# The order of the products inside a piece of weights: K tile by K tile over four output tiles

## The edit

The first and the last piece of each block, joined last pieces (`tail`) and the block "f" keep the old order. For every other piece, the step of the first output tile does the products of all four tiles, with the K tile in the outer loop and the output tile in the inner one; the steps of the other three tiles have no products left. Their side work stays at its step numbers. The signal that the piece was read is still given once, behind its last product.

```diff
+            def unit_step(blk, u):
+                slot, width = split_no[u] % SPLIT, len(blk.tiles) * P
+                t_.wait_ge(lo_split, split_no[u] + 1)
+                for i, kt in enumerate(blk.kts[u - blk.units[0]]):
+                    wait_operand(blk, kt)
+                    for x, tile in enumerate(blk.tiles):
+                        bank = bank_of(tile)
+                        cols = "pair" if blk.stage == "conv" and tile.j[0] == "gate_b" else blk.cols
+                        a_hi, a_lo, a_both = moving(blk, cols, kt)
+                        at = i * width + x * P
+                        wh, wl = w_hi[:, slot, at:at + P], w_lo[:, slot, at:at + P]
+                        if cols == "pair":
+                            t_.e.matmul(bank[:, 0:SEQ], wl, a_hi, start=False, stop=False, skip_group_check=True)
+                            mm = t_.e.matmul(bank[:, :], wh, a_both, start=False, stop=False, skip_group_check=True)
+                        else:
+                            to = bank[:, 0:a_hi.shape[-1]]
+                            t_.e.matmul(to, wh, a_hi, start=False, stop=False, skip_group_check=True)
+                            t_.e.matmul(to, wh, a_lo, start=False, stop=False, skip_group_check=True)
+                            mm = t_.e.matmul(to, wl, a_hi, start=False, stop=False, skip_group_check=True)
+                mm.then_inc(unit_read)
...
-                        product_step(blk, units, x)
+                        if units[0] in (blk.units[0], blk.units[-1]) or len(units) > 1 or blk.stage == "f":
+                            product_step(blk, units, x)
+                        elif x == 0:
+                            unit_step(blk, units[0])
```

## What the kernel has to compute

```python
z = h @ w_in                                    # first block: q, k, v, convolution gates
y = concat([attn, conv]); y @ w_out
(silu(h @ w_gate) * (h @ w_up)) @ w_down
...
h = x @ w_in[layer]                             # second block: q, k, v, pool input, gates
a @ w_branch_attn, p @ w_branch_pool, m @ w_out
f(h @ w_ff1) @ w_ff2
```

## Where the time went without the edit

| | |
|---|---|
| time, median of 3 | 2526.17 us (2525.10 to 2526.18) |
| the profiled execution: its own time / its span | 2526.3 us / 2524.5 us |
| TensorE matmuls | 2476.4 us busy, 98% of the span |
| TensorE weight loads | 2225.1 us, 88% |
| VectorE / ScalarE / GpSimd | 65% / 46% / 11% |
| DMA of weights | 56.3% of the DMA engines' time |
| chain that ended last | TensorE 93%, VectorE 4%, ScalarE 1%, issue 1% |

### One profiled run, no edit

The page is one execution under the profiler, slowest core; times in us unless marked ns, Lnnn a source line. Parts: engine busy times, 40 slices in busy tenths (PEclk is TensorE's granted clock), DMA queues, the critical chain, the costliest instruction groups (busy, mean ns, idle before and its releaser), DMA issues.

```text
span 2524.5 us, 38027 instructions
## 1 busy us (share of the span) xinstructions
PE 2476.4 (98%) x15546; PEld 2225.1 (88%) x15546; DVE 1648.6 (65%) x2557; ACT 1169.7 (46%) x1643; POOL 282.5 (11%) x303
## 2 busy tenths in 40 slices
PE   7999999999999999999999999999999999999996
PEld 7998888888888888888888888888998999999985
DVE  6545567666666666667666756668875665765776
ACT  5444445544443443445554544544543443443443
POOL 2001111000000000001220202024100110100133
PEclk9999999999999999999999999999999999999998
DMA  5554345566656666566555466565556566566552
GB/s 195 189 166 130 123 150 176 189 193 188 186 190 185 191 191 186 183 191 197 184 185 158 144 209 190 183 189 180 170 193 188 184 185 188 171 198 187 179 179 93
DMA packets 125758, 450.22 MB, mean 178 GB/s; under 512 B 13840, under 2 KB 16400, under 8 KB 125584
## 3 DMA queue, kind: packets, MB, share of 16 engines
q1 hardware_dynamic: 125584, 447.80, 56.3%
HBM read 445.65 MB, written 2.10 MB: 177 GB/s over the span
## 4 chain that ended last, share of the span: by engine, by line
PE 93%; DVE 4%; ACT 1%; issue 1%; DMA 0%; POOL 0%; SPq 0%; ACTq 0%; POOLq 0%; DVEq 0%
PE out_bank L525 43%; PE out_bank L524 22%; PE out_bank L528 7%; PE out_bank L529 7%; PE out_bank L530 7%; PE out_bank L521 3%; PE out_bank L522 2%; DVE w_lo L1086 1%; ACT w_hi L731 1%; PE side_bank L600 0%; DMA raw<-in_w_in 0%; PE side_bank L599 0%; PE out_bank L547 0%; PE side_bank L638 0%; DVE work L1103 0%
## 5 line engine op out<-in xcount | busy, mean ns | idle before, releaser
L1086 DVE TENSOR_TENSOR w_lo<-raw,w_hi 128x1024 fp32r<-128x1024 f32 x842 | 1046.6, 1249 | 633.1 <-ACT w_hi L731 632.2
L731 ACT CAST w_hi<-raw 128x1024 fp32r<-128x1024 f32 x842 | 877.5, 1048 | 952.8 <-PE out_bank L525 757.6
L525 PE MATMUL out_bank<-a_op,w_hi 128*128 128x512 f32 x3720 | 1316.8, 395 | 0.0
L524 PE MATMUL out_bank<-a_op,w_lo 128*128 128x256 f32 x3720 | 1046.3, 281 | 0.8 <-DVE w_lo L1086 0.8
L525 PEld LDWEIGHTS out_bank<-a_op,w_hi 128*128 128x128 f32 x3720 | 699.1, 188 | 150.2
L524 PEld LDWEIGHTS out_bank<-a_op,w_lo 128*128 128x128 f32 x3720 | 699.5, 188 | 13.0 <-DVE w_lo L1086 2.1
L525 PE MATMUL out_bank<-b_op,w_hi 128*128 128x512 f32 x1104 | 392.7, 396 | 0.0
L524 PE MATMUL out_bank<-b_op,w_lo 128*128 128x256 f32 x1104 | 309.3, 280 | 0.0
L529 PE MATMUL out_bank<-b_op,w_hi 128*128 128x258 f32 x1024 | 291.8, 285 | 0.0
L528 PE MATMUL out_bank<-b_op,w_hi 128*128 128x258 f32 x1024 | 290.1, 283 | 0.2 <-DVE w_lo L1086 0.2
L530 PE MATMUL out_bank<-b_op,w_lo 128*128 128x258 f32 x1024 | 287.9, 281 | 0.0
(11 more groups left out here) (248 smaller groups left out, 1930.5 us busy)
## 6 DMA issues: line engine op xcount, KB each, us to landing
raw<-in_w_ff SPq DMA_DIRECT2D x256, 512.0 KB, 4.2
raw<-in_w_in SPq DMA_DIRECT2D x224, 512.0 KB, 3.6
raw<-in_w_gu SPq DMA_DIRECT2D x176, 512.0 KB, 4.2
raw<-in_w_down SPq DMA_DIRECT2D x88, 512.0 KB, 4.2
raw<-in_w_out SPq DMA_DIRECT2D x64, 512.0 KB, 4.2
raw<-in_w_ba SPq DMA_DIRECT2D x16, 512.0 KB, 3.7
raw<-in_w_bp SPq DMA_DIRECT2D x16, 512.0 KB, 4.0
h<-in_tokens SPq DMA_DIRECT2D x8, 272.0 KB, 8.4
```

Of the source, the lines that this page charges most:

```text
L524: t_.e.matmul(bank[:, 0:SEQ], wl, a_hi, start=False, stop=False, skip_group_check=True)
L525: mm = t_.e.matmul(bank[:, :], wh, a_both, start=False, stop=stop, skip_group_check=True)
L731: a.e.copy(w_hi[:, m % SPLIT, :], raw[:, u % RAW, :]).then_inc(hi_split)
L1086: v_.e.tensor_tensor(w_lo[:, m % SPLIT, :], raw[:, u % RAW, :], w_hi[:, m % SPLIT, :].bitcast(F32), ALU.subtract).then_inc(lo_split)
```

## Timing with the edit

About level: a run takes 0.22% less time than it did.

| | before | changed |
|---|---|---|
| median of 20 runs | 2526.23 us (2524.45 to 2528.01) | 2520.85 us (2518.94 to 2522.29) |
| ratio | | 0.9978, 95% interval 0.9972 to 0.9985 |
| span of the profiled execution | 2524.5 us | 2517.8 us |

The change made the kernel 5.4 us faster, 0.2%; the forecast was 2529 us and a range that began at 2519.

The account below looks back on a forecast made before the run. TensorE was taken to bound the kernel, busy 98% of the span where the change acts. 2526 + 6 (stalls) - 2 (fewer switches) = 2530, taken as 2529 us since the sums don't fall beside the probabilities everywhere; range 2519 to 2540.

Parts of the forecast that it names:

- More bank changes bring nothing, at most 7 us: Pair products on TensorE: starts 0.35 us apart whether the bank changes or not; 0 us, at most about 2,400 handovers of 0.003 us.
- About 6 us of new stalls: Convolution stretch: losing the products between squares' sums and turned probabilities costs 0.6 to 0.8 us for each of 8 heads.
- Waits for that release: TensorE waiting for VectorE's L1227 to free the side bank for the turned probabilities' second half; 2.5 us in 4 places before.
- About 2 us back from fewer changes between products and side work: After side work a product starts its successor 0.20 us later, not 0.12; some 30 of these 0.08 us go.
- its rival: Handovers within a bank cost 0.003 us or more and side work is covered: 2519 us; faster overall had chance 0.15.

## Afterwards

### Why the prediction was wrong

The prediction was 2529 us, with 2519 to 2540 as its range and only 0.15 for faster; the kernel went from 2526.2 to 2520.9 us, faster by 0.2%.

**The main cause.** At 341 us, in the last convolution block, TensorE waited 2.23 us for diagonals that VectorE builds for the group norm, and just behind that wait its granted clock was 0.50 for 3.4 us. The change puts the products of four output tiles ahead of the side work of their four steps. TensorE then comes to those diagonals when they are ready: the wait is gone, the clock stays at 1.00, and the stretch from 277 to 366 us goes from 88.8 to 85.5 us. With this arrangement in that one block alone, five pieces of 842 and the old order of products, the kernel took 2522.9 us against 2525.8. With it in all middle pieces, in the old order, it took 2522.2 against 2526.1; the extra lies in 1335 to 1448 us (112.6 to 111.5 us), where among others a wait of 0.8 us for the values of the second block's attention is gone.

**More bank changes bring nothing, at most 7 us: right for the pairs it was read from, open for ff1.** Where there are only pairs and no side work, a block of gate and up takes 22.37 us with every second pair changing bank and 22.37 with every pair. In ff1, with three matmuls of 258 columns to a product, four blocks took 0.37 us less (114.89 and 114.52 us with the pair block beside them), 0.004 us for each of the 96 handovers that now go to another bank, an estimate. The order of the K tiles changed with them, so the bank and the order are not told apart. Over the middle stretches all of it came to 2.1 us.

**About 6 us of new stalls because the squares' sums come to stand right ahead of the turned probabilities: this is the step that failed.** The forecast put 0.6 to 0.8 us on each of eight heads for losing the products between the two; the term measured 0, and without it the sum would have been 2524. Waits for that release are 2.5 us in 4 places before and after, and the two came together in three heads only. I had taken the distance to VectorE's answer from heads in which VectorE was in the middle of a split of weights (1.23 us) when the sums came. Where the two now stand together, in middle pieces, VectorE was idle: it freed the bank at 253.60, for example, and TensorE's second half started at 253.65. The four waits that remain lie in first and last pieces, which the change leaves alone and in which VectorE also has finished tiles to take.

**About 2 us back from fewer changes between products and side work: not seen.** The forecast took some 30 fewer; the trace has 80 runs of side work in place of 89. With the side work moved and the old order, the stretch from 80 to 277 us has 28 such runs of side work in place of 31 and takes 197.6 us in place of 197.5. With the same grouping but the side work ahead of the products, the kernel took 2547.4 us against 2526.2. So grouping alone brings no gain; what counts is which way the side work moves against the products.

**What the sum left out.** The wait list of before had 2.6 us for the diagonals, a little above the 2.5 us that the prediction looked at. The prediction asked only which waits lose their cover. All side work of a middle piece moves behind more products, so every producer of its operands on another engine also gains time, and a wait on one of them shrinks. Idle time before side work, summed over its matmuls in the traces, fell from 3.3 to 1.4 us in 277 to 366 us, and from 2.0 to 1.0 in 1335 to 1448. The measured time lies near the 2519 that the forecast gave to its rival (handovers within a bank cost 0.003 us or more, and the side work is covered). Of that rival only the cover came true, and the bulk of the gain is a wait and a clock spell that it did not name, so the nearness is luck.

**The clock's part.** Of the 3.2 us that the one block brought in its stretch, 1.9 are idle time; the other 1.3 come with the spell at half clock. That spell stood behind that wait in all four profiles that had the wait and the side work in its old place, and in none of the three without the wait. That the wait brings the spell is read from these seven profiles; no run took away one and left the other. The Trainium skill, "TensorE: Matmul & The Clock Gate", section "Terms", puts the price of such a spell at its length times the share of the clock withheld, which would be 1.7 us for 3.4 us at half rate, an estimate by that page; the traces have 1.3 us beside the wait.

**The K order's part is small, and its cause is open.** With the new order and the side work in its old place, the profile shows 1.35 us less in ff1 and ff2 and 0.4 less in 549 to 1335 us, but the median was 2526.2 against 2526.1. The executions of that kernel had a mean granted clock of 0.9929 in place of 0.9935, about 1.5 us more withheld by estimate, which would take back most of the saving; why the clock was lower is not known. The changed kernel was 1.3 us below the one with only the side work moved (2520.9 and 2522.2, from different rounds), though its middle stretches were 2.4 us shorter; its mean clock was lower too, 0.9936 against 0.9945. The start and the end vary by more than 1.3 us from one execution to the next. That ff1's blocks became shorter with the new order is seen in every profile that has it; why is not known.

### What to carry to other kernels

Where one engine runs a long stream of products with small dependent work set between them, list its waits for that work and ask of each how far a change moves the waiting instruction behind its producer; a shift later can be worth more than the purpose of the change. Independent work that has to be done anyway is best put between an operand's producer and the first user of it. A wait of two microseconds on TensorE can cost more than its length, so look at the granted clock behind it before pricing it.

### What the runs showed of the hardware

- A single wait of 2.23 us in a stream that is otherwise dense was followed by 3.4 us at half clock, which began 1.2 us after TensorE had started again (342.96 to 344.2). In the three other profiles with this wait (2.23 to 2.26 us) it began 0.2, 0.8 and 0.2 us after. Shorter waits are not alike: with the side work ahead of the products, three waits of 1.8 us for VectorE ended at 221.4, 256.4 and 292.9 us, and only at the third was the clock at half (292.7 to 296.1). The Trainium skill, "TensorE: Matmul & The Clock Gate", section "HAM oscillation — how this bites in real kernels", tells of DMA waits of about 3 to 5 us between bursts of matmuls that send TensorE back to the slow level. The traces agree that waits and slow spells go together, but here waits of 2.2 us, for another engine, had the spell behind them each time.
- Accumulating matmuls of 256 and 512 columns took the same whether the next pair went to the same bank or another: 0.35 us a pair and 22.37 us for a block of 64 pairs in both orders.
- The time of a piece depends a little on the order of its products. In two ff1 blocks without side work, the middle pieces (24 matmuls of 258 columns) took 2.873 to 2.915 us in the old order and 2.858 to 2.897 in the new one, piece by piece the same within 0.001 us in executions of kernels with the same order. These have the activations `b_op`. With pairs on `b_op` it shows too, less: most blocks of 48 pairs of the down projection took 16.88 and 16.86 us. With pairs on `a_op` the middle pieces of gate and up took 2.80 us in both orders.
- Two executions of one program differ in how often and when the granted clock falls during the uneven start: 72.5 and 70.7 us for the same stretch. Much of the spread of the times, 2524.5 to 2528.0, can be of this kind: of the 33 executions of the kernel before timed beside the first experiments, the 17 with a mean granted clock of 0.993 took 2526.9 us on average and the 16 with 0.994 took 2525.3.
